# Mixer stage of a two-layer hybrid decoder: gate values normalised along rows, gate scale and bias applied in PSUM, small matmuls on strips, output projection in two halves

**Profiler page.** How to read it: one execution, slowest core, us unless ns; L and a number is a source line. 1 busy time by engine, 2 the same in 40 slices (tenths; PEclk the granted TensorE clock), 3 DMA queues, 4 the chain that set the end, 5 groups by cost and what they waited for, 6 DMA issues and landing times.

```text
span 1200.8 us, 24294 instructions
## 1 busy us (share of the span) xinstructions
PE 1174.3 (98%) x7924; PEld 1147.4 (96%) x7924; DVE 656.7 (55%) x917; ACT 542.5 (45%) x803; POOL 821.6 (68%) x428
## 2 busy tenths in 40 slices
PE   5999999999999999999999999999999999999998
PEld 5999999999889999999999999999987999999998
DVE  6887763137967544532148776611678664454222
ACT  4444444443755444444443444444347554444444
POOL 4777667765766676766767777677568566667667
PEclk8999999999999999999999999999999999999999
DMA  6445445566335544435555444455661464444455
GB/s 256 157 143 159 153 114 144 148 188 197 105 117 160 166 154 144 151 118 147 162 170 160 156 144 145 123 146 167 187 208 64 134 172 149 149 148 135 133 146 172
DMA packets 71543, 182.79 MB, mean 152 GB/s; under 512 B 10042, under 2 KB 24770, under 8 KB 71490
## 3 DMA queue, kind: packets, MB, share of 16 engines
q1 hardware_dynamic: 71200, 181.07, 49.3%
q10 hardware_dynamic: 290, 1.10, 0.2%
HBM read 178.55 MB, written 3.58 MB: 152 GB/s over the span
## 4 chain that ended last, share of the span: by engine, by line
PE 47%; POOL 27%; issue 22%; DVE 2%; POOLq 1%; ACT 1%; DMA 0%; DVEq 0%; ACTq 0%; SPq 0%
POOL w_lo L458 25%; PE bank L561 15%; PE bank L564 15%; PE bank L562 15%; POOL win L494 1%; DMA x<-in_xT 0%; DVE xg_lo L1030 0%; ACT xg_hi L821 0%; POOLq L457 0%; POOL conv_y L479 0%; POOL tmp L476 0%; PE bank L765 0%; PE bank L618 0%; PE bank L718 0%; PE bank L609 0%
## 5 line engine op out<-in xcount | busy, mean ns | idle before, releaser
L458 POOL TENSOR_TENSOR w_lo<-raw,w_hi 128x1024 fp32r<-128x1024 f32 (+2 forms) x356 | 777.8, 2191 | 368.7 <-ACT w_hi L836 368.2
L561 PE MATMUL bank<-xg_hi,w_hi 128*128 128x320 f32 x1664 | 522.7, 314 | 19.4 <-DVE xg_lo L1030 17.4
L836 ACT ACTIVATE w_hi<-raw 128x1024 fp32r<-128x1024 f32 (+2 forms) x356 | 342.4, 962 | 438.8 <-PE bank L564 406.1
L562 PE MATMUL bank<-xg_lo,w_hi 128*128 128x320 f32 x1664 | 518.1, 311 | 0.0
L564 PE MATMUL bank<-xg_hi,w_lo 128*128 128x320 f32 x1664 | 517.8, 311 | 0.0
L561 PEld LDWEIGHTS bank<-xg_hi,w_hi 128*128 128x128 f32 x1664 | 315.6, 190 | 25.2 <-DVE xg_lo L1030 19.6
L562 PEld LDWEIGHTS bank<-xg_lo,w_hi 128*128 128x128 f32 x1664 | 316.0, 190 | 0.8
L564 PEld LDWEIGHTS bank<-xg_hi,w_lo 128*128 128x128 f32 x1664 | 315.9, 190 | 0.0
L561 PE MATMUL bank<-h_hi,w_hi 128*128 128x320 f32 x704 | 217.5, 309 | 0.0
L562 PE MATMUL bank<-h_lo,w_hi 128*128 128x320 f32 x704 | 217.5, 309 | 0.0
L564 PE MATMUL bank<-h_hi,w_lo 128*128 128x320 f32 x704 | 217.5, 309 | 0.0
(11 more groups left out here) (171 smaller groups left out, 725.5 us busy)
## 6 DMA issues: line engine op xcount, KB each, us to landing
raw<-in_w SPq DMA_DIRECT2D x228, 512.0 KB, 3.9
raw<-in_w SPq DMA_DIRECT2D x64, 384.0 KB, 3.1
raw<-in_w SPq DMA_DIRECT2D x64, 320.0 KB, 2.9
k_all<-in_cache_kT SPq DMA_DIRECT2D x32, 128.0 KB, 2.8
v_past<-in_cache_v SPq DMA_DIRECT2D x32, 128.0 KB, 2.8
x<-in_xT SPq DMA_DIRECT2D x2, 640.0 KB, 6.2
cst<-in_consts ACTq DMA_DIRECT2D x1, 997.0 KB
out_yT<-x SPq DMA_DIRECT2D x1, 960.0 KB, 7.8
```

Source lines behind the costliest of these rows:

```text
L458: pool.tensor_tensor(w_lo[:, j, 0:count * P], raw[:, j, 0:count * P], w_hi[:, j, 0:count * P].bitcast(F32), ALU.subtract).then_inc(split.s ...
L561: pe.matmul(out, hi, in_hi[:, k, :], start=first and n == 0, stop=False)
L562: pe.matmul(out, hi, in_lo[:, k, :], start=False, stop=False)
L836: act.activation(w_hi[:, j, 0:count * P], raw[:, j, 0:count * P], ACT.Copy).then_inc(split_hi.sem, 1)
```

**Old kernel.**

| | before |
|---|---|
| time, median of 3 (lowest to highest) | 1200.98 us (1200.74 to 1203.38) |
| profiled execution: its time, its span | 1202.89 us, 1200.8 us |
| PE (TensorE) busy | 1174.3 us, 98% |
| PEld (its weight loads) busy | 1147.4 us, 96% |
| DVE (VectorE) busy | 656.7 us, 55% |
| ACT (ScalarE) busy | 542.5 us, 45% |
| POOL (GpSimd) busy | 821.6 us, 68% |
| PE waits by the profile: for `xg_lo`, in total | 17.4 us, 7 times |
| PE waits by the profile: for `mix_lo`, in total | 1.5 us, 2 times |

**Reference program.**

```python
z = rmsnorm(x, mix_norm) @ w_in                 # 1024 -> 2048 columns
q = rmsnorm(q per head, q_norm); k = rmsnorm(k per head, k_norm)
att  = softmax(q k^T / 8 - alibi, causal) @ v   # 4 heads x 64; the sample also reads 256 cached keys
pool = ((window mean - u) @ pool_w) * pool_scale
conv = silu(layernorm(depthwise31(a * sigmoid(g)))) @ conv_pw
u, v = gelu(d_in)                               # 256 columns each
v = v * rsqrt(mean(v * v, -1) + eps) * gate_gain        # also an output, for the sample's rows
gmlp = u * (tril(spatial_w) @ v + spatial_b)    # per chunk of 128 positions, 4 head groups
x = x + concat(att, pool, conv, gmlp) @ w_out   # 1024 -> 1024
```

**Change tried.**

- The gate's values are transposed to token rows before they are normalised. ScalarE squares each row with a running sum, one number per token; root and reciprocal act on three columns; the factor is the scale of the copy to `w_tok`. The square sum by a matmul of ones is gone, as are the root and reciprocal on 128x320.
- Gain and bias of the gate are applied by VectorE in PSUM; the bias arrives spread over the partitions by DMA, and its matmul is gone. The gated product stays in PSUM. The normalised sample rows are transposed back for their output.
- The head sums of q and k go to four 32-column strips of the array and their spreading comes from four 32-row strips. Scores, prompt attention, gate matmuls and batch attention are reordered so that neighbours use different halves or strips.
- Copies to `q_pad` and `k_all` move from VectorE to ScalarE. GpSimd's late convolution taps move in between its weight splits. Orders of work change on all engines.
- The first four output columns run k-tiles 6, 7, 2, 3 for all four slots, and then 4, 5, 0, 1 for all four; the other four stay as they were.

```diff
             def qk_sums(L):
...
                 for t in range(4):
-                    mm = pe.matmul(bank[4][0:8, 0:TOK], hsum[:, t, :], qk_square[:, t, :], start=t == 0, stop=t == 3)
+                    mm = pe.matmul(bank[4][32 * t:32 * t + 32, 0:TOK], views["hsum"], qk_square[:, t, :], start=True, stop=True)
             def qk_spread(L):
...
                 for t in range(4):
-                    pe.matmul(bank[QK_BANK[t]][:, 0:TOK], hrep[0:8, t, :], qk_root, start=True, stop=True).then_inc(qk_rep.sem, 1)
+                    rows = slice(32 * t, 32 * t + 32)
+                    pe.matmul(bank[QK_BANK[t]][:, 0:TOK], spread[rows, :], qk_root[rows, :], start=True, stop=True).then_inc(qk_rep.sem, 1)
-            def gate_square_sum(L):
-                for c in range(GT):
-                    mm = pe.matmul(bank[6][:, 0:TOK], ones[:, :], gm_sq[:, c, :], start=c == 0, stop=c == 1)
             def spatial_gates(L):
...
-                for c in range(GT):
-                    pe.matmul(bank[c][:, 0:TOK], sel[0:HEADS, c, :], bias_sp[:, :], start=True, stop=False, skip_group_check=True)
...
+                for c in range(GT):
+                    for t in range(2):
+                        for h2 in range(2):
+                            g, lanes = 2 * c + h2, slice(64 * h2, 64 * h2 + 64)
+                            pe.matmul(bank[c][lanes, t * P:(t + 1) * P], w_tok[:, t, g * 64:(g + 1) * 64], w_sp[:, g, :],
+                                      start=True, stop=True, skip_group_check=True)
...
+                for c in range(GT):
+                    mm = pe.transpose(bank[1][:, TOK + c * NS:TOK + (c + 1) * NS], w_tok_s[:, c * P:(c + 1) * P], ident[0:NS, 0:NS])
+            def half_columns(L, half):
+
+                for j in range(4):
+                    if half == 0:
+                        pe.wait_ge(split.sem, split.at(L, BASE_O * 4 + j + 1))
+                    for n in range(4 * half, 4 * half + 4):
+                        k, count = MIX_ORDER[n]
+                        if j == 0:
+                            pe.wait_ge(mix_ok.sem, mix_ok.at(L, count))
+                        hi, lo = w_hi[:, j, n * P:(n + 1) * P], w_lo[:, j, n * P:(n + 1) * P]
+                        pe.matmul(bank[j][:, 0:TOK], hi, mix_hi[:, k, :], start=n == 0, stop=False, skip_group_check=True)
+                        pe.matmul(bank[j][:, 0:TOK], hi, mix_lo[:, k, :], start=False, stop=False, skip_group_check=True)
+                        mm = pe.matmul(bank[j][:, 0:TOK], lo, mix_hi[:, k, :], start=False, stop=n == 7, skip_group_check=True)
+                    if half == 1:
+                        mm.then_inc(slots.sem, 1)
...
+                column(L, BASE_I, T_I, 1, 3, 2)
+                batch_scores(L)
+                gate_value_rows(L)
                 column(L, BASE_I, T_I, 1, 3, 1)
-                batch_scores(L)
-                gate_square_sum(L)
-                column(L, BASE_I, T_I, 1, 3, 2)
                 conv_mean(L)
                 column(L, BASE_I, T_I, 1, 3, 3)
+                conv_variance(L)
                 prompt_attention_transposes(L)
                 value_rows(L)
-                conv_variance(L)
-                gate_value_rows(L)
+                batch_probabilities(L)
+                sample_value_rows(L)
                 prompt_attention(L)
-                batch_probabilities(L)
+                new_probabilities(L)
                 spatial_gates(L)
                 batch_attention(L)
-                conv_map(L)
                 pool_map(L)
                 batch_attention_transposes(L)
-                with pe.Fori(0, IT_O) as i:
...
+                conv_map(L)
+                half_columns(L, 0)
+                half_columns(L, 1)
+                for j in range(4):
+                    bank_free(L, 4 + T_O + j)
+                    use_slot(L, BASE_O, 1, j, bank[j][:, 0:TOK], [k for k, _ in MIX_ORDER], mix_hi, mix_lo, True, True)
...
+                act.wait_ge(gm_inv.sem, gm_inv.at(L, 1))
+                act.activation(w_tok[:, 0, :], bank[6][:, 0:GT * P], ACT.Identity, scale=stat[:, 48:49])
...
                 for c in range(GT):
+                    gain_c = vec[:, bass.ds(L * NV + (V_GG + c), 1)]
                     dve.wait_ge(gm_mm.sem, gm_mm.at(L, c + 1))
-                    dve.tensor_tensor(gated[:, c, :], z_u[:, c, :], bank[c][:, 0:TOK], ALU.mult).then_inc(gm_ok.sem, 1)
+                    dve.scalar_tensor_tensor(out=bank[c][:, 0:TOK], in0=bank[c][:, 0:TOK], scalar=gain_c, in1=bias_sp[:, c, :],
+                                             op0=ALU.mult, op1=ALU.add).then_inc(gm_ok.sem, 1)
...
+                    dve.tensor_tensor(bank[c][:, 0:TOK], z_u[:, c, :], bank[c][:, 0:TOK], ALU.mult).then_inc(gm_ok.sem, 1)
```

More of the change, by code:

```diff
@@ L80 @@
 NC_ = sum(n for _, n in CONSTS)
-SMALLS = 8
+SMALLS = 7
+SPREADS = 4
+CONST_LOADS = 3 + SPREADS
 STATES = 9
@@ L280, in hybrid_decoder @@
         gelu_ok = sig("gelu_ok", 4)
[L281 to L282 removed]
+        gm_sq_ok = sig("gm_sq_ok", 3)
         gm_rt = sig("gm_rt", 1)
[L284 removed]
+        gm_inv = sig("gm_inv", 1)
+        gm_state = sig("gm_state", 2)
+        bias_in = sig("bias_in", 16 * HEADS)
+        bias_ok = sig("bias_ok", 3)
         gm_tr = sig("gm_tr", 2)
@@ L425, in _ @@
                 hold(sp, slots.sem, slots.at(L, 4 * BASE_I))
-                sp.wait_ge(consts_in.sem, 48)
+                for g in range(HEADS):
+                    lanes = slice(64 * (g % 2), 64 * (g % 2) + 64)
+                    sp.dma_start(bias_sp[lanes, g // 2, 0:P],
+                                 sp_b[bass.ds(L, 1), g, :].to_broadcast([64, P])).then_inc(bias_in.sem, 16)
+                sp.wait_ge(consts_in.sem, 16 * CONST_LOADS)
                 with sp.Fori(0, DEC_B // 4) as n:
@@ L459, in split_iteration, with late_history_tap @@
                                        w_hi[:, j, 0:count * P].bitcast(F32), ALU.subtract).then_inc(split.sem, 1)
[L461 to L466, removed]
+            def late_history_tap(L, n):
+                if n == 0:
+                    pool.wait_ge(glu_ok.sem, glu_ok.at(L, 4))
+                    hold(pool, batch_taps.sem, batch_taps.at(L, batch_taps.per))
                 rows = conv_in[:, :, CONV_HIST + SEQ:].rearrange("p c (b t) -> p c b t", b=DEC_B)
                 sums = conv_y[:, :, SEQ:TOK].rearrange("p c (b t) -> p c b t", b=DEC_B)
[L469 to L479, removed]
+                products = late_products.rearrange("p c (b t) -> p c b t", b=DEC_B)
+                k = CONV_HIST - DEC_T + 1 + n
+                weights = vec[:, bass.ds(L * NV + (V_CW + k * GT), GT)].rearrange("p (c b t) -> p c b t", b=1, t=1)
+                if n:
+                    hold(pool, late_taps.sem, late_taps.at(L, 2 * n))
+                pool.tensor_tensor(products, rows[:, :, :, k:k + DEC_T], weights.to_broadcast([P, GT, DEC_B, DEC_T]),
+                                   ALU.mult).then_inc(late_taps.sem, 1)
+                pool.wait_ge(late_taps.sem, late_taps.at(L, 2 * n + 1))
+                pool.tensor_tensor(sums, sums, products, ALU.add).then_inc(late_taps.sem, 1)
             def window_sums(L):
@@ L536, in _ @@
                     split_iteration(L, BASE_D1, i, HALVES11)
-                with pool.Fori(0, IT_I) as i:
+                with pool.Fori(0, 2) as i:
                     split_iteration(L, BASE_I, i, HALVES8)
-                late_history_taps(L)
+                for i in range(2, IT_I):
+                    for j in range(4):
+                        split_iteration(L, BASE_I, i, HALVES8, range(j, j + 1))
+                        late_history_tap(L, 4 * (i - 2) + j)
                 window_sums(L)
@@ L635, in value_rows, with sample_value_rows, gate_value_rows @@
                 mm.then_inc(v_tr.sem, 1)
-                pe.wait_ge(sp_ok.sem, sp_ok.at(L, 3))
-                pe.matmul(bank[1][0:NS, 256:288].rearrange("p (g t) -> p g t", g=HEADS), views["e8"][0:8, :],
-                          w_sp[0:8, :, 0:DEC_T], start=True, stop=True).then_inc(sp_rep.sem, 1)
+            def sample_value_rows(L):
                 for c in range(GT):
-                    mm = pe.transpose(bank[1][0:NS, c * P:(c + 1) * P], z_v[:, c, SEQ:TOK], ident)
+                    mm = pe.transpose(bank[0][0:NS, c * P:(c + 1) * P], z_v[:, c, SEQ:TOK], ident)
                 mm.then_inc(v_tr.sem, 1)
+            def gate_value_rows(L):
+                pe.wait_ge(gelu_ok.sem, gelu_ok.at(L, 2))
+                for c in range(GT):
+                    for t in range(2):
+                        mm = pe.transpose(bank[6][:, t * 2 * P + c * P:t * 2 * P + (c + 1) * P], z_w[:, c, t * P:(t + 1) * P], ident)
+                mm.then_inc(gm_tr.sem, 1)
+                for c in range(GT):
+                    mm = pe.transpose(bank[0][0:NS, c * P:(c + 1) * P], z_w[:, c, SEQ:TOK], ident)
+                mm.then_inc(gm_tr.sem, 1)
             def batch_scores(L):
@@ L699, in prompt_attention @@
                 for c in range(GT):
```

(72 more changed lines are left out.)

195 lines of the change are left out of this document (80 added, 115 removed).

**Forecast.** TensorE, busy for 98% of the span, was taken to bound the kernel. Per layer 8 us of matmul time plus 1 of clock, less 3 of waits and 3 for halves, gave 3 us, 6 in all: 1195 us, range 1186 to 1203.

**After the run.** Change in run time: +1.0%.

The changed kernel takes 1213.73 us (median of 4 runs, 1213.01 to 1214.9) beside 1200.86 us for the kernel before (4 runs): a ratio of 1.0105, with a 95% interval of 1.0086 to 1.0124. It is 1% slower; 1195 us was forecast. The profiled execution has a span of 1211.2 us beside 1200.8 us.

What follows compares the result with a forecast made beforehand.

Steps and rivals of the forecast that it cites:

- about 8 us of matmul time leave each layer, 1 us comes back from the clock: Mixer matmuls on TensorE: strips, dropped bias and square-sum matmuls, paired halves save 8 us per layer; shorter strips regain up to 1.
- 3 us of new waits per layer: Small mixer matmuls: TensorE gets ahead of VectorE and of ScalarE, which gains pad copies and row squares; 3 us charged.
- the first finished column comes 5.2 us later, less 1.4 us of hidden waits: Output projection: first column after five halves, 8.6 us, not 3.4; halves hide 1.4 us of mixer waits; net loss about 3.
- VectorE's chain runs at its own pace of 3.6 us per column: VectorE beside the output projection: its chain, 3.6 us per column, can't make up for the late start; next norm ends later.
- The way to the other side that the forecast named: ScalarE's longer chain holds TensorE up 7 us per layer after the last input column; with the late residual chain, 1204 us.

**Why the prediction was wrong.**

**The main cause.** Running the first four output columns in two halves made the kernel slower: with the first four output columns run whole again, and all else of the change kept, the kernel took 1191.83 us, 0.56% less than the kernel before (0.40 to 0.73%), where the full change takes 1.05% more; the halves put into the old kernel alone gave 1218.75 us, 1.87% more (1.48 to 2.26%; 1.6% by the medians, as one run of four took 1227.58 us). TensorE's waits for `xg_lo`, the low part of the next norm's input, 17.4 us in the old kernel, are 30.9 us in the full change and 16.9 us with whole columns. Between the two versions of the changed kernel lie 1.6%, some 19.4 us or 9.7 us per layer, give or take 1.5 (1.0105 / 0.9944, times 1200 us).

**Step: about 8 us of matmul time leave each layer, 1 us comes back from the clock. Held as a sum; the clock's part only in the second layer.** In the first layer the old kernel takes 53.1 us from the head sums of q and k to the output projection and the new one 48.8, though it waits 2.7 us for ScalarE's squares and 2.0 us for its copies of the sample's attention: 4.3 us and some 4.4 us of added waits (0.35 us of waits were there before) make 8.7 us. The head sums and their spreading went from 4.7 to 1.5 us. The clock gave nothing on balance there: it went from 0.86 to 1.00 at 300 to 312 us, but it fell to 0.83 at 320 to 330 us, behind the 2.7 us wait, where it had been 1.00. In the second layer the new kernel has no such dip, and 4.1 us and 5.9 us of added waits make 10.0 us. The Trainium skill, page "TensorEngine Tiling (Array Packing)", section "Theoretical Speedup", has up to four times for a dimension of 32; here 2.3 us became 0.7 and 2.4 us became 0.8, about three times each.

**Step: 3 us of new waits per layer. Too small.** They were 4.7 us in the first layer and 6.3 in the second (ahead of the variance, the probabilities, the batch scores and the pooling map). They lower the gain, and are not the loss: with whole columns they are still there (12.1 us in all, 11.0 in the full change), and the kernel is faster than the old one.

**Step: the first finished column comes 5.2 us later, less 1.4 us of hidden waits. The lateness held, the hidden waits did not.** The first addition to `x` came 9.36 us after the start of the projection, and 4.31 us after it with whole columns: 5.05 us. The old kernel waits only 0.8 us per layer for the last mixer parts (1.5 us is the sum of both layers), and with whole columns in the new kernel hardly any of that was left to hide (its 4.31 us is less than the old 4.95 by 0.64). The forecast's own two terms give 3.8 us, of which it charged 3.

**Step: VectorE's chain runs at its own pace of 3.6 us per column, before and after, so that the end moves by the late start alone. This failed.** The chain (addition to `x`, `xg_lo`, sum of squares) can't make up for the late start, as was forecast, but the pace is not VectorE's own. Its operations are 0.5 us long, and those with two inputs in SBUF are stretched by GpSimd's weight splits. In the old kernel each finished column frees a weight slot, which is rounded and split, and `xg_lo` ends 0.35 us behind that split: the chain's 3.52 us per column are TensorE's (24 matmuls, 0.147 us apart). With the splits cut to 32 of 1024 columns a column took 2.4 us and VectorE caught up, for 1188.42 us in all, a time that also holds the work left out. The halves release the slots close together, so ScalarE rounds two in a row and GpSimd splits two in a row, 5.04 us, and now the sum of squares waits as well (0.48 us became 2.70): 4.0 us per column, 32.0 us for the chain and not 28.4. With a wait that lets each split follow the one before only after its end was seen, the pairs went away, the chain took 29.9 us and the kernel 1207.22 us, 0.57% less than the full change (some 3.4 us per layer), with the first column as late as ever. With only two columns halved the first one came 3.5 us earlier, the pairs stayed, and the kernel took 1205.9 us, 0.64% less than the full change (some 3.8 us per layer). So both parts count: per layer 5.05 us of lateness (9.36 against 4.31 us with whole columns) and 3.6 us of pairing.

**Term left out: the clock after the waits.** TensorE waits 2.3, 2.2 and 3.3 us for the last `xg_lo`s and is granted the half clock, 0.50 at 374 to 384 us, while the old kernel had 1.00. Behind the last wait its matmuls start 0.27 us apart for 5 us more, and then 0.147 us apart. In the trace the lag grows from 4.2 us at the sum of squares to 6.4 us three steps on: 2.2 us more (1.9 in the second layer).

**The sum.** 5.05 + 3.6 + 2.2 = 10.9 us per layer for the halves by the traces, where the two ratios give 9.7, and the forecast had 3. Against it stands what the rest of the change gains: 3.4 us per layer by the run with whole columns (0.56%), 4.3 and 4.1 us in the trace of the full change, where the forecast had 6. At the seam between the layers the changed kernel got 2.2 us back (its lag fell from 6.4 to 4.2 us; the old one waits there 2.01 us for a weight split, at a mean clock of 0.79 over 8 us, the new one 1.27 us at 1.00); why was not tried. The way to the other side that the forecast named, 7 us of waits for ScalarE and 1204 us, had the sign and not the cause.

**What to carry to other kernels.**

Before a column order is changed, look at what a finished column starts: a chain on another engine that is as slow as the producer turns a late first result into a late end. And split a chain's pace into its operations' own time and what they wait for: a pace that contains another engine's 2.4 us is that engine's schedule, and releasing buffers closer together can make it worse. Work saved on the bounding engine is best tried apart from a new order of its work: here one was worth 0.56%, and the other cost 1.6%.

**What the runs showed that was not expected.**

- VectorE, ScalarE and GpSimd can lock into a rhythm that outlasts its cause: pairs of splits began at two slots and held for eight columns, 7.95 us per two, with two columns halved as with four.
- The same wait placed a third of a microsecond later decides whether it helps: after the end of the last split, 3.75 us per column (1207.22 us); after the end of `xg_lo`, 4.1 us (1213.9 us).
- Three waits of 2.2 to 3.3 us within 11 us, on a TensorE that had been busy until then, cost their length and then the half clock for 5 us after the last of them, 2.2 us in the first layer and 1.9 in the second.
